# Splitting the last chunk's direction sum and gate product between VectorE and GpSimd

**Profiler page.** The page is one execution under the profiler, slowest core; times in us unless marked ns, Lnnn a source line. Parts: engine busy times, 40 slices in busy tenths (PEclk is TensorE's granted clock), DMA queues, the critical chain, the costliest instruction groups (busy, mean ns, idle before and its releaser), DMA issues.

```text
span 463.8 us, 6911 instructions; the slowest of 8 cores (460.9 to 463.8 us)
## 1 busy us (share of the span) xinstructions
PE 391.2 (84%) x2403; PEld 194.1 (42%) x2403; DVE 222.3 (48%) x297; ACT 204.7 (44%) x343; POOL 92.9 (20%) x102
## 2 busy tenths in 40 slices
PE   0059497988986663998999999999999999999994
PEld 0057373433452321443546444444444444444441
DVE  0244174984889889679765344334430222102221
ACT  0954066656797989348754333333330111110121
POOL 1603045957634432400001001100000000000000
PEclk9998789999999666799999999999999999999999
DMA  8999998851099992968997959999602211222211
GB/s 251 228 172 169 159 169 171 200 74 24 0 152 189 226 183 54 154 210 174 241 176 129 154 99 133 156 171 164 104 2 90 90 47 62 75 93 90 90 47 45
DMA packets 13378, 60.51 MB, mean 130 GB/s; under 512 B 1792, under 2 KB 4512, under 8 KB 8736
## 3 DMA queue, kind: packets, MB, share of 16 engines
q0 software_dynamic: 5584, 35.59, 49.4%
q1 hardware_dynamic: 7760, 24.48, 15.5%
HBM read 86.20 MB, written 9.45 MB: 206 GB/s over the span
## 4 chain that ended last, share of the span: by engine, by line
PE 73%; DMA 11%; ACT 7%; issue 5%; DVE 3%; POOL 0%; DVEq 0%; ACTq 0%; SPq 0%; POOLq 0%
PE ps L605 24%; PE ps L622 24%; DMA RD<-mod_w_p 8%; PE ps L372 5%; PE ps L469 4%; PE ps L401 3%; DMA vecs_s<-vecs 2%; PE ps L433 2%; PE ps L328 2%; PE ps L517 2%; PE ps L452 2%; PE ps L437 1%; PE ps L420 1%; PE ps L481 1%; ACT RF L634 1%
## 5 line engine op out<-in xcount | busy, mean ns | idle before, releaser
L622 PE MATMUL ps<-XB,XA 128*128 128x512 bf16 x512 | 110.7, 379 | 0.0
L622 PEld LDWEIGHTS ps<-XB,XA 128*128 128x128 bf16 x512 | 50.1, 98 | 60.4
L1004 DVE TENSOR_TENSOR XA<-STG 128x512 bf16<-128x512 f32 x64 | 44.2, 691 | 64.6 <-ACT STG L771 64.6
L771 ACT ACTIVATE STG<-ps 128x512 f32<-128x512 f32 x64 | 38.0, 597 | 69.6 <-PE ps L605 68.8
L605 PE MATMUL ps<-RC,RD 128*128 128x512 bf16 x256 | 55.6, 379 | 0.0
L1014 DVE SCALAR_TENSOR_TENSOR STG<-ps,stat,RF 128x1024 f32<-128x1024 f32 x7 | 9.0, 1283 | 81.4 <-ACT stat L795 81.4
L791 ACT ACTIVATE STG<-ps 128x1024 bf16<-128x1024 f32 x7 | 7.2, 1024 | 85.9 <-PE ps L622 85.9
L605 PEld LDWEIGHTS ps<-RC,RD 128*128 128x128 bf16 x256 | 25.0, 98 | 30.2
L605 PE MATMUL ps<-RC,XA 128*128 128x512 bf16 x128 | 28.1, 379 | 1.7 <-DVE RC L910 1.7
L372 PE MATMUL ps<-RC,XA 128*128 128x512 bf16 x128 | 28.6, 379 | 0.4 <-ACT STG L652 0.4
L469 PE MATMUL ps<-XA,RD 128*128 128x512 bf16 x128 | 28.7, 379 | 0.0
(11 more groups left out here) (212 smaller groups left out, 600.2 us busy)
## 6 DMA issues: line engine op xcount, KB each, us to landing
XB<-w_down_p POOLq DMA_DIRECT2D x8, 1024.0 KB, 21.4
XA<-mod_w_p POOLq DMA_DIRECT2D x5, 1024.0 KB, 17.0
XB<-mod_w_p POOLq DMA_DIRECT2D x4, 1024.0 KB, 17.3
RD<-w_up_p POOLq DMA_DIRECT2D x4, 1024.0 KB, 18.0
STG<-x_scratch SPq DMA_DIRECT2D x8, 512.0 KB, 4.0
y<-STG SPq DMA_DIRECT2D x7, 512.0 KB, 2.7
RD<-mod_w_p POOLq DMA_DIRECT2D x3, 1024.0 KB, 31.9
STG<-x_p SPq DMA_DIRECT2D x1, 2048.0 KB, 9.1
```

What stands on the lines that cost most here:

```text
L622: ins = pe.matmul(PS[t % 4][:, hf * 512:(hf + 1) * 512], lhsT=actT[:, c, t * 128:(t + 1) * 128], rhs=wdn[:, c, hf * 512:(hf + 1) * 512], s ...
L771: act.activation(out=RL[n % 4], in_=bank(n % 4 if n < 12 else n % 8), func=AF.Relu).then_inc(f_relu, 1)
L1004: dve.tensor_tensor(out=actT[:, c, th * 512:th * 512 + 512], in0=rl, in1=rl, op=ALU.mult).then_inc(f_act, 1)
```

**Old kernel.**

- median of 3 runs: 466.14 us (465.46 to 466.83)
- the profiled execution's own time: 465.29 us
- its span, slowest core: 463.8 us (all cores 460.9 to 463.8 us)
- TensorE matmul busy: 391.2 us, 84% of the span
- VectorE busy: 222.3 us, 48%
- ScalarE busy: 204.7 us, 44%
- GpSimd busy: 92.9 us, 20%
- share of the chain that ended last: TensorE 73%, DMA 11%, ScalarE 7%, issue 5%, VectorE 3%, GpSimd 0%

**Task.**

```python
hs_f, hl_f = lru_scan(a_f, u_f, h0_f, reverse=False)
hs_b, hl_b = lru_scan(a_b, u_b, h0_b, reverse=True)
lru = (hs_f + hs_b).astype(x.dtype) * jax.nn.gelu(lg)

mix = jnp.concatenate([attn, lru], axis=-1) @ w_out[l]
x = x + gate1 * rmsnorm(mix, g_post_mix[l])

h2 = rmsnorm(x, g_pre_mlp[l]) * (1.0 + scale2) + shift2
f = jnp.square(jax.nn.relu(h2 @ mlp_w_up[l])) @ mlp_w_down[l]
x = x + gate2 * rmsnorm(f, g_post_mlp[l])
```

**Modification.** Two things are changed. First, the last chunk's sum and product are divided by token: VectorE does tokens 0 to 511 (the new `dve_sum`, with semaphores hsum3 and mixl3_ok), GpSimd tokens 512 to 1,023. The first output tile waits for VectorE's half and for chunks 0 to 2; tile 4, the first of the upper half, waits for GpSimd's. The x reload and GpSimd's weight loads wait for both. Second, all four tables of slots are new: nearly every piece of the mixing stage has another place among its neighbours on TensorE, ScalarE and VectorE. The table rows shown are those of the end of the stage; the rows for gates, lx, pv, rp, tanh, a, u, tap, ux and GpSimd's small pieces change in the same way.

```diff
-    "mixt": (range(0, 8), [31, 43, 69, 81, 99, 117, 127, 137]),
-    "mod": (range(4, 12), [4, 24, 42, 50, 83, 111, 116, 126]),
+    "mixt": (range(0, 8), [29, 49, 67, 83, 102, 110, 130, 137]),
+    "mod": (range(4, 12), [4, 26, 38, 47, 82, 117, 125, 131]),
-    "s": (range(2, 75, 2), [0, 2, 5, 6, 10, 18, 19, 22, 25, 27, 29, 35, 41, 45, 49, 52, 54, 59, 60, 64, 65, 72, 77, 78, 80, 85, 88, 91, 95, 103, 104, 109, 110, 112, 113, 115, 120]),
+    "s": (range(2, 75, 2), [0, 3, 5, 7, 8, 18, 22, 23, 25, 27, 32, 33, 39, 44, 48, 51, 53, 56, 60, 63, 70, 71, 75, 79, 80, 84, 86, 93, 95, 101, 108, 109, 111, 112, 115, 122, 124]),
-    "exp": (range(0, 75, 2), [0, 1, 2, 3, 5, 7, 9, 11, 13, 14, 16, 18, 19, 21, 23, 25, 26, 27, 29, 30, 36, 37, 38, 40, 41, 42, 44, 46, 50, 51, 54, 56, 57, 58, 59, 60, 61, 62]),
+    "exp": (range(0, 75, 2), [0, 1, 2, 3, 6, 9, 10, 11, 12, 14, 16, 18, 19, 22, 23, 25, 27, 28, 30, 32, 35, 36, 37, 38, 41, 42, 43, 45, 49, 51, 54, 55, 57, 58, 59, 60, 61, 62]),
-    "sqrt": (range(1, 4), [22, 43, 55]),
+    "sqrt": (range(1, 4), [21, 44, 56]),
-    "dmod": (range(4, 12), [2, 8, 15, 21, 37, 56, 61, 64]),
-    "mixc": (range(0, 8), [11, 20, 29, 38, 46, 57, 60, 65]),
-    "norm": (range(0, 16), [4, 7, 13, 14, 24, 25, 31, 32, 43, 44, 47, 48, 58, 59, 62, 63]),
+    "dmod": (range(4, 12), [2, 9, 13, 21, 38, 59, 63, 65]),
+    "dsum": (range(0, 1), [61]),
+    "mixc": (range(0, 8), [10, 22, 29, 37, 46, 51, 60, 66]),
+    "norm": (range(0, 16), [3, 7, 14, 15, 24, 25, 28, 32, 43, 44, 47, 48, 57, 58, 62, 64]),
-    "scan0": (range(1, 4), [23, 41, 54]),
-    "scan1": (range(1, 4), [27, 42, 55]),
+    "scan0": (range(1, 4), [19, 41, 55]),
+    "scan1": (range(1, 4), [27, 42, 56]),
-    "x1": (range(0, 1), [66]),
+    "x1": (range(0, 1), [67]),
-    "edge2": (range(1, 4), [6, 16, 19]),
-    "pdma": (range(0, 7), [4, 5, 7, 10, 14, 20, 21]),
+    "edge2": (range(1, 4), [5, 14, 19]),
+    "pdma": (range(0, 7), [4, 6, 10, 15, 17, 20, 22]),
-    "sum": (range(1, 4), [15, 18, 22]),
+    "sum": (range(1, 4), [13, 18, 21]),
...
@@ -464,6 +465,8 @@
 
             if t >= 2:
                 pe.wait_ge(e_tmp, t - 1)
+            if t == 4:
+                pe.wait_ge(mixl_ok, 4)
             for hf in range(2):
                 for c in range(8):
                     ins = pe.matmul(PS[t % 2][:, hf * 512:(hf + 1) * 512], lhsT=mixT[:, c, t * 128:(t + 1) * 128], rhs=wout[:, c, hf * 512:(hf + 1) * 512], start=c == 0, stop=c == 7)
@@ -564,7 +567,8 @@
                     if c == 0:
                         pe.wait_ge(d_wout, 16)
                         pe.wait_ge(p_ok, NU // 2)
-                        pe.wait_ge(mixl_ok, 4)
+                        pe.wait_ge(mixl_ok, 3)
+                        pe.wait_ge(mixl3_ok, 1)
                         pe.wait_ge(mixc_ok, 2)
                     else:
                         pe.wait_ge(mixa_ok, 15)
@@ -886,6 +890,15 @@
                 at = 255 if dd == 0 else 0
                 dve.tensor_copy(out=fs3, in_=hs.rearrange("p (s n) -> p s n", s=4)[:, :, at:at + 1]).then_inc(fs_ok, 1)
 
+        def dve_sum(dve):
+            dve.wait_ge(hs_ok, 8)
+            dve.wait_ge(fs_ok, 8)
+            dve.wait_ge(mixl_ok, 3)
+            dve.wait_ge(glg_ok, 8)
+            dve.tensor_tensor(out=HS[0][:, 0:512], in0=HS[0][:, 0:512], in1=HS[1][:, 0:512], op=ALU.add).then_inc(hsum3, 1)
+            dve.wait_ge(hsum3, 1)
+            dve.tensor_tensor(out=mixT[:, 7, 0:512], in0=HS[0][:, 0:512], in1=GLG[:, 3, 0:512], op=ALU.mult).then_inc(mixl3_ok, 1)
+
         def dve_x1(dve, t):
 
             xt, tmp = X1[t], ET[t % 2]
@@ -970,6 +983,8 @@
             for what, c in DVE_ORDER:
                 if what == "mixc":
                     dve_mixc(dve, c)
+                if what == "dsum":
+                    dve_sum(dve)
                 if what == "norm":
                     dve_norm(dve, c)
                 if what == "x1":
@@ -1082,10 +1097,11 @@
 
         def pool_sum(pool, c):
             pool.wait_ge(fs_ok, 2 * c + 2)
-            pool.tensor_tensor(out=HS[0], in0=HS[0], in1=HS[1], op=ALU.add).then_inc(hsum, 1)
+            cols = slice(0, NT) if c < 3 else slice(512, NT)
+            pool.tensor_tensor(out=HS[0][:, cols], in0=HS[0][:, cols], in1=HS[1][:, cols], op=ALU.add).then_inc(hsum, 1)
             pool.wait_ge(hsum, c + 1)
             pool.wait_ge(glg_ok, 8)
-            pool.tensor_tensor(out=mixT[:, 4 + c, :], in0=HS[0], in1=GLG[:, c, :], op=ALU.mult).then_inc(mixl_ok, 1)
+            pool.tensor_tensor(out=mixT[:, 4 + c, cols], in0=HS[0][:, cols], in1=GLG[:, c, cols], op=ALU.mult).then_inc(mixl_ok, 1)
 
         def gpsimd_program(pool):
 
@@ -1163,6 +1179,7 @@
                         pool_wup(pool, 0)
 
             pool.wait_ge(mixl_ok, 4)
+            pool.wait_ge(mixl3_ok, 1)
             pool.wait_ge(gemv_ok, 8)
             pool.wait_ge(d_xe[1], 16)
             pool_wup(pool, 1)
@@ -1226,6 +1243,7 @@
                 sp_mbr(sp, n)
             sp.wait_ge(mixa_ok, 16)
             sp.wait_ge(mixl_ok, 4)
+            sp.wait_ge(mixl3_ok, 1)
             sp.wait_ge(gemv_ok, 8)
             sp.dma_start(out=XB[:, 12288:16384], in_=x_d[:, 4096:8192]).then_inc(d_xe[1], 16)
             sp.wait_ge(fst_cp, 1)
```

More of the change, by code:

```diff
@@ L67 @@
 PE_AT = {
[L68 to L73, removed]
-    "mixt": (range(0, 8), [31, 43, 69, 81, 99, 117, 127, 137]),
-    "mod": (range(4, 12), [4, 24, 42, 50, 83, 111, 116, 126]),
+    "gate0": (range(1, 4), [6, 58, 89]),
+    "gate1": (range(1, 4), [13, 64, 90]),
+    "gate2": (range(1, 4), [16, 69, 96]),
@@ L76 @@
+    "gate3": (range(1, 4), [31, 77, 99]),
+    "lx0": (range(2, 4), [24, 43]),
+    "lx1": (range(2, 4), [37, 50]),
+    "mixt": (range(0, 8), [29, 49, 67, 83, 102, 110, 130, 137]),
+    "mod": (range(4, 12), [4, 26, 38, 47, 82, 117, 125, 131]),
     "out": (range(0, 2), [136, 138]),
-    "pv": (range(0, 64), [9, 11, 12, 13, 14, 15, 16, 23, 28, 32, 33, 34, 37, 38, 39, 40, 44, 46, 48, 51, 53, 55, 56, 57, 61, 63, 68, 70, 71, 73, 75, 76, 79, 82, 84, 86, 89, 93, 94, 96, 98, 100, 101, 102, 105, 106, 107, 108, 114, 118, 119, 121, 122, 123, 124, 125, 128, 129, 130, 131, 132, 133, 134, 135]),
@@ L78 @@
-    "rp": (range(6, 10), [1, 3, 20, 21]),
-    "s": (range(2, 75, 2), [0, 2, 5, 6, 10, 18, 19, 22, 25, 27, 29, 35, 41, 45, 49, 52, 54, 59, 60, 64, 65, 72, 77, 78, 80, 85, 88, 91, 95, 103, 104, 109, 110, 112, 113, 115, 120]),
+    "pv": (range(0, 64), [9, 10, 11, 12, 14, 15, 17, 19, 28, 30, 34, 35, 36, 40, 41, 42, 45, 46, 52, 54, 55, 57, 59, 61, 62, 65, 66, 68, 72, 73, 74, 76, 78, 81, 85, 87, 88, 91, 92, 94, 97, 98, 100, 103, 104, 105, 106, 107, 113, 114, 116, 118, 119, 120, 121, 123, 126, 127, 128, 129, 132, 133, 134, 135]),
@@ L80 @@
+    "rp": (range(6, 10), [1, 2, 20, 21]),
+    "s": (range(2, 75, 2), [0, 3, 5, 7, 8, 18, 22, 23, 25, 27, 32, 33, 39, 44, 48, 51, 53, 56, 60, 63, 70, 71, 75, 79, 80, 84, 86, 93, 95, 101, 108, 109, 111, 112, 115, 122, 124]),
 }
 ACT_AT = {
-    "a0": (range(1, 4), [10, 33, 48]),
-    "a1": (range(1, 4), [12, 35, 53]),
-    "exp": (range(0, 75, 2), [0, 1, 2, 3, 5, 7, 9, 11, 13, 14, 16, 18, 19, 21, 23, 25, 26, 27, 29, 30, 36, 37, 38, 40, 41, 42, 44, 46, 50, 51, 54, 56, 57, 58, 59, 60, 61, 62]),
-    "lxc0": (range(2, 4), [15, 24]),
@@ L86 @@
-    "lxc1": (range(2, 4), [20, 28]),
+    "a0": (range(1, 4), [8, 31, 48]),
+    "a1": (range(1, 4), [15, 40, 53]),
+    "exp": (range(0, 75, 2), [0, 1, 2, 3, 6, 9, 10, 11, 12, 14, 16, 18, 19, 22, 23, 25, 27, 28, 30, 32, 35, 36, 37, 38, 41, 42, 43, 45, 49, 51, 54, 55, 57, 58, 59, 60, 61, 62]),
+    "lxc0": (range(2, 4), [13, 24]),
+    "lxc1": (range(2, 4), [20, 26]),
     "sq": (range(0, 1), [63]),
-    "sqrt": (range(1, 4), [22, 43, 55]),
-    "tanh0": (range(1, 4), [4, 31, 45]),
-    "tanh1": (range(1, 4), [6, 32, 47]),
@@ L91 @@
-    "tanh2": (range(1, 4), [8, 34, 49]),
+    "sqrt": (range(1, 4), [21, 44, 56]),
+    "tanh0": (range(1, 4), [4, 29, 46]),
+    "tanh1": (range(1, 4), [5, 33, 47]),
+    "tanh2": (range(1, 4), [7, 34, 50]),
     "tanh3": (range(1, 4), [17, 39, 52]),
@@ L94 @@
 DVE_AT = {
-    "a20": (range(1, 4), [9, 30, 45]),
-    "a21": (range(1, 4), [10, 36, 50]),
-    "dmod": (range(4, 12), [2, 8, 15, 21, 37, 56, 61, 64]),
-    "mixc": (range(0, 8), [11, 20, 29, 38, 46, 57, 60, 65]),
-    "norm": (range(0, 16), [4, 7, 13, 14, 24, 25, 31, 32, 43, 44, 47, 48, 58, 59, 62, 63]),
+    "a20": (range(1, 4), [4, 30, 45]),
+    "a21": (range(1, 4), [11, 35, 50]),
+    "dmod": (range(4, 12), [2, 9, 13, 21, 38, 59, 63, 65]),
+    "dsum": (range(0, 1), [61]),
+    "mixc": (range(0, 8), [10, 22, 29, 37, 46, 51, 60, 66]),
+    "norm": (range(0, 16), [3, 7, 14, 15, 24, 25, 28, 32, 43, 44, 47, 48, 57, 58, 62, 64]),
     "rope": (range(6, 10), [0, 1, 5, 6]),
-    "scan0": (range(1, 4), [23, 41, 54]),
-    "scan1": (range(1, 4), [27, 42, 55]),
+    "scan0": (range(1, 4), [19, 41, 55]),
+    "scan1": (range(1, 4), [27, 42, 56]),
     "tap0": (range(2, 4), [16, 26]),
[L104 to L109, removed]
```

(24 more changed lines are left out.)

**Forecast.** The prediction had the projection wait for TensorE's own list, not the sum. Split 0, up to 1.7 us gained against shifted waits of unknown sign: net put at -0.9 us, giving 465.2 us, range 462.6 to 468.2.

**After the run.** Change in run time: +0.71%.

| | before | after |
|---|---|---|
| median of 9 runs | 466.2 us | 469.59 us |
| after / before | | 1.0071 [1.0043, 1.0098] |
| the profiled execution's own time | 465.29 us | 469.58 us |
| slowest core in it | core 7, 463.8 us | core 2, 468.0 us |

A forecast was written before the change was run, and what follows sets the result against it.

The forecast's parts named there:

- the term for shifted waits in the rest of the stage: Rest of the mixing stage: waits shifted by the new order, set against the gain; sign unreadable, no size given.
- strongest way to slower: Around chunks 2 and 3: VectorE or ScalarE wait more, last scans 2 to 3 us later, 468.5 us; slower given 0.26.
- The split, said to be worth 0: Last chunk's sum and product: GpSimd's part halves to 2.2 us, mixT ready about 2 us sooner, worth 0 to the end.
- The slack: Between GpSimd's last product, ending at 193.2 us, and the output projection at 197.04 us: 3.8 us to spare.
- The new tail, said to save up to 1.7 us: End of stage: mod piece 10 behind the last scores, perhaps at full clock, saves up to 1.7 us; last exponential earlier.

**Why the prediction was wrong.**

The change has two parts, of which the title names only the first: it split the last chunk's sum between VectorE and GpSimd, and it gave every engine a new order of pieces. The forecast was 465.2 us, in a range of 462.6 to 468.2; measured were 469.59 us, 1.0071 [1.0043, 1.0098] times before.

**The main cause: the new order of pieces ahead of the last chunk's square root (the front).** With that part of the order new, and all else as before, the kernel took 468.83 us, 1.0081 [1.0051, 1.0111] times before. The rest of the change taken alone: the new order of the last pieces (the tail) 0.9971 [0.9959, 0.9983], the split 1.0015 [1.0000, 1.0030]. The three sum to +0.67%, the whole measured +0.71%. The output projection shows the same: counted from the backward scan of chunk 0, which comes ahead of all that was reordered, it started at 97.5 us on the median core before, at 99.4 with the new front alone and at 99.3 with the whole change, and from its start to the end all three take 266.0 us.

**The step that failed** is the term for shifted waits in the rest of the stage. The prediction said that their sign could not be read, and then put the net with a gain of up to 1.7 us at -0.9 us, which is to count them as 0.8 us at most. They were worth +0.81%, 3.8 us of 466 by the ratio (its interval is 2.4 to 5.2 us; the medians are 3.0 us apart). The sum also had no term for cores that part from each other, which made about half of the loss (below). Its own strongest way to slower, the last scans 2 to 3 us late and 468.5 us in all, is what came: chunk 3's backward scan started 2.6 us later on the median core (89.0 us after the backward scan of chunk 0, before 86.4), though the delay was there in full by chunk 1 and not only around chunks 2 and 3. What was given as one outcome among others should have carried more than 0.26: nearly every piece of a 100 us stretch had moved, and the gain argued for lay in its last 15 us.

**How those microseconds arise.** ScalarE's total busy time is 204.7 us in both profiles, so no work was added to it; what changed is when its pieces and VectorE's can start. At 28 us after the backward scan of chunk 0 both kernels are level, to 0.1 us. Then chunk 1's backward scan comes 2.7 us late (49.1 us, before 46.4). Two suspects were tried and fell. Both are projections of eight matmuls for the LRU, "lx" pieces. With the first moved behind the scores next to it the ratio was 1.0049 [1.0022, 1.0075], and with an exponential put back too, 1.0061 [1.0040, 1.0082]; the 3.4 to 6.8 us at half the clock that this was to remove stayed on seven of eight cores. The second piece ran 1.89 us in before and 3.62 us, at the lower clock, in the new order. With it later, ScalarE's wait for it fell from 2.9 to 0.6 us and the exponential behind it came 2.7 us sooner, and yet the scan came no earlier (49.3 us) and the ratio was 1.0097 [1.0078, 1.0116].

The traces show what the scan stood behind. VectorE takes its pieces in the order of its table, and ahead of the scan come a norm of attention and one tap (a step of the LRU's convolution, 1.28 us). The norm waits for TensorE's pv piece 23 (attention weights times values), which in before stood ahead of the second lx piece and ended at 40.0 to 40.8 us. In the new order that lx piece, two scores and a gate stand ahead of it, it ends at 46.0 to 48.0 us, the norm starts 0.1 us later and the scan 2.2 us behind the norm, on all eight cores; the last product that the scan reads had been ready since 42.5 us. With the second lx piece later it still stood ahead of pv 23 (45.7 to 47.7 us), which is why that move could not help. This is read from the traces; no run moved pv 23 within the new order, nor the norm or the scan.

With the old order up to that scan (no split, the rest new) the scan was on time, but chunk 2's square root then came 4.3 us late, with 3.1 us of waits for the masked scores where before had 0.3, and the ratio was 1.0040 [1.0024, 1.0057]. So both halves of the new front delay the scans, each through waits of its own. The halves do not add up: the second half new, alone, made chunk 3's scan 3.7 us late, both halves new 2.6 us. Taking the new tail's 0.29% off again gives the second half an estimated 0.69% of the 0.81%. The first half new alone, up to chunk 1's scan and old behind it, was not tried, so how the halves act on each other stays open.

**The slowest core.** Over the timed runs that the ratios use (38 of before in three of four jobs, 8 of after), the mean core went from 462.8 to 464.4 us, 1.7 us more, and the mean slowest core from 464.3 to 467.7, 3.4 us more. With the 17 runs of the fourth job, in which before itself took more (467.0 us), the steps are 1.3 and 3.0 us. About half of the loss is the spread between cores that run the same program. Windows of 154 to 178 us in after (busy time of PE, PEld, DVE, ACT, POOL, then granted clock, DMA share, GB/s), core 0 and core 2:

```profile
154.00:178.00 24.00, 14.48 (x175) 7.62 (x177) 22.36 (x30) 22.24 (x22) 12.04 (x8) 0.86 0.96 201
```

```profile
154.00:178.00 24.00, 16.90 (x136) 7.61 (x136) 20.96 (x25) 19.29 (x19) 10.26 (x8) 0.50 0.88 190
```

Core 2 was granted half of the clock in the whole stretch, did 39 matmul pieces fewer in it with more busy time, and ScalarE did 2.95 us less. It ended at 468.0 us, core 0 at 463.2. In before the cores had 0.69 to 0.78 in that stretch. In the timed runs a core's mean clock was 0.94 or less in 3 of 440 cases before and in 10 of 64 after; cores of after with a mean clock about 0.938 took 467.1 us, about 0.952 464.8, about 0.962 461.7. So the new order draws the low clock on a core more often, and one core of eight suffices. The loss of the average core is another matter. From 90 us to the projection its time at the lower clock is the same, 29.9 us before and 29.4 after (mean of eight cores in the profiled execution), and with the new front alone it is 25.2 us, less than before, and the projection comes 1.9 us late all the same. Cores with 27.3 us at the lower clock start the projection at 97.0 us before and 98.8 after, cores with 30.7 us at 97.7 and 99.7 (means, from the backward scan of chunk 0). So some 2 us are lost by the order at the same clock, and the further 3.0 us of core 2 (102.7 us) go with 10.2 us more at the lower clock. Why that core gets the longer stretch was not told apart. The Trainium skill, page "TensorE: Matmul & The Clock Gate", section "Part 1: The HAM clock gate", says that the clock has two states, 1.2 and 2.4 GHz, and that the point of the change-over varies from run to run of one kernel. The traces have only these two levels (a granted share of 0.5 or 1.0 at any moment), and here the change-over differed between cores of one execution, with means of 0.50 and 0.86 in the same stretch.

**The split, said to be worth 0 and to have the last rows of mixT (the projection's input) ready 2 us sooner.** The slack was read rightly: before, GpSimd's whole product ended at 193.2 us, 3.8 us ahead of the projection. The step that missed is that both halves end sooner. GpSimd's does: with the split alone it ended 2.4 us sooner than its whole product had. VectorE's half takes only 0.68 + 0.69 us, but it stands in VectorE's queue behind the copy of the attention rows (mixc 6), which waits for TensorE's transposes, which stand behind a mod piece. On core 7, with the whole change, it ended at 199.10 us, and the projection started 0.26 us after it; counted from the backward scan of chunk 0 that is 5.2 us later than GpSimd's whole product before, 2.9 us of which are the later last scan. With the split alone it ended 4.0 us later on the median core; on core 0 the copy starts at 196.45 us, the product ends at 198.26, TensorE is idle for 0.85 us until the projection, and the kernel took 466.66 us for 465.87, 1.0015 [1.0000, 1.0030]. 3.8 us of slack were spent and a small new wait was made. The Trainium skill, page "Perfetto Trace Analysis", section "Tensor Engine Instruction (MATMUL, LD_WEIGHTS)", says that VectorE's execution queue is strictly first in, first out; the trace agrees: the last scan ended at 191.60 us, so VectorE's half had its input, and it started at 197.63, behind the copy.

**The new tail, said to save up to 1.7 us.** This step held: with the new tail alone the kernel took 464.37 us, 0.9971 [0.9959, 0.9983], -1.35 us by the ratio. The mechanism is the one named: mod piece 10 behind the last scores took 2.50 us instead of 3.60 (not 1.89, since it began while the clock was still low), the last exponential started 2.0 us sooner on the median core, and 0.8 us went back because both mod pieces now stand between it and the projection (a gap of 4.9 us for 4.1).

**The range.** Its upper end, 468.2, lay below the prediction's own slower way, 468.5. A range for a change that reorders a whole stage has to hold the outcome that the text itself gives a quarter.

**What to carry to other kernels.**

Work moved to a faster engine is timed by where it stands in that engine's queue, not by its length: find the piece in front of it and when that one's input comes. A change that reorders a whole stage at once has a term for the stretch that it seems to leave alone, and that term may be larger than the gain that was argued; build the front, the tail and the side change alone, which here summed to +0.67% for a whole of +0.71%, with intervals of 0.1 to 0.3% on each. When a piece is late, look first at what stands ahead of it in its own engine's queue and what that waits for: here two moves were tried at a wait of another engine, and neither touched the piece that held the scan. On several cores judge by the slowest one: compare mean and slowest core, and the granted clock of both, ahead of the search for a piece to blame.

**What the runs showed of the hardware.**

One program in one execution, on cores with the same work, was granted a mean TensorE clock from 0.50 to 0.86 in the same 24 us, and the time spent at the 1.2 GHz level between 90 us and the projection was 20.5 to 30.7 us on seven cores and 41.0 us on the eighth. In before it was 27 to 34 us on all eight. Over the eight cores the projection came about 0.27 us later for each us more at the lower level, in either kernel (an estimate, by a line through the eight). The core at the lower clock was the slowest, 2.2 us behind the next.

An add of two 128x512 f32 tiles took 1.25 us on GpSimd and 0.68 us on VectorE, the product into bf16 1.15 and 0.69 us. The Trainium skill, page "GPSIMD Engine Reference", section "4.1 Engine selection", gives about 2x for elementwise operations of two inputs; the trace has 1.8 and 1.7.
